# A GpSimd gather kernel: activations of the dot products read from PSUM banks instead of SBUF

## What was changed

The dots of a stage's first tile read the activations from PSUM banks 6 and 7, where ScalarE puts a copy: at once in the first stage, and in the later ones after the last add of the stage before has read those banks. Dots that stand before that add in VectorE's program, and the first two after it, still read `xe`. From the first V sum on the banks hold sums again. In the last stage the second tile's dots read a copy in banks 0 and 1. What used banks 6 and 7 in between moves: the transposes of the expert numbers go to bank 5, the turned rows of the first routing take banks 0 and 1 (one place instead of two), and their products banks 2 and 3.

```diff
--- before.py
+++ after.py
@@ -385,7 +385,7 @@
         y_out = ctx.enter_context(nc.semaphore("y_out"))

         x_ = lasting("ids_ready ids_bank idsT_ready ids_spun xe_ready spread_x u_free v_free gelu_ready weighed turned wT_ready "
-                     "band_zero band_ready acc_parts acc_read")
+                     "band_zero band_ready acc_parts acc_read placed")
         loaded = [ctx.enter_context(nc.semaphore(f"loaded{k}")) for k in range(SLOTS)] + [ctx.enter_context(nc.semaphore("loaded_moved"))]
         places = Places()

@@ -443,6 +443,11 @@
         ring = [span(slots, k * D, D) for k in range(SLOTS)]
         moved = [span(region_t, MT * TM - D, D), xe[:, 2, :]]
         ring += moved[0:1]
+
+        place = {"first": ps[:, 6:8, :].rearrange("p b n -> p (b n)"), "second": ps[:, 0:2, :].rearrange("p b n -> p (b n)")}
+        LAST = len(STAGES) - 1
+
+        summed = [0]

         def row_at(what, g):

@@ -855,6 +860,9 @@

             if s and g == 0:
                 pe.wait_ge(q.zero_set, 1)
+            if s:
+
+                pe.wait_ge(x_.idsT_ready, s)
             for j in range(16):
                 if j >= 3:
                     pe.wait_ge(q.wcol_ready[j % 3], 16 * (j // 3))
@@ -1432,22 +1440,24 @@

                 what = (0, crossed_all[i])
                 row = row_at(what, 0)
-                if i < 2:
-                    pe.wait_ge(*((q.q_ready, 16), (q.top_done, 16))[i])
+                if i == 0:
+                    pe.wait_ge(q.q_ready, 16)
                 else:
-                    pe.wait_ge(q.rows_copied, i - 1)
+                    pe.wait_ge(q.rows_copied, i)
                 pe.wait_ge(loaded[places.slot(what)], places.landed(what))
                 for c in range(KC):
-                    mm = nc.tensor.transpose(ps[:, 2 * (i % 2) + c // 4, c % 4 * P:c % 4 * P + P], row[:, c * P:(c + 1) * P], ident)
+                    mm = nc.tensor.transpose(ps[:, c // 4, c % 4 * P:c % 4 * P + P], row[:, c * P:(c + 1) * P], ident)
                 mm.then_inc(q.rows_turned, 1)

             def cross(i):

                 pe.wait_ge(q.rows_copied, i + 1)
+                if i == 0:
+                    pe.wait_ge(q.top_done, 16)
                 if i >= 2:
                     pe.wait_ge(x_.u_free, crossed_all[i - 2] + 1)
                 for c in range(KC):
-                    mm = nc.tensor.matmul(ps[:, (5, 7)[i % 2], 0:P], turned_rows[i % 2][:, c * P:(c + 1) * P], hT[:, c, tok(0)],
+                    mm = nc.tensor.matmul(ps[:, 2 + i % 2, 0:P], turned_rows[i % 2][:, c * P:(c + 1) * P], hT[:, c, tok(0)],
                                           start=(c == 0), stop=(c == KC - 1), skip_group_check=True)
                 mm.then_inc(q.cross_bank, 1)

@@ -1464,10 +1474,8 @@
             for due, kind, u, b in steps:
                 yield due
                 if kind == 0:
-                    if k.tile0:
-                        pe.wait_ge(x_.acc_read, k.tile0)
                     for a in range(2):
-                        mm = nc.tensor.transpose(ps[:, 6, tok(a)], eid_f[:, tok(a)], ident)
+                        mm = nc.tensor.transpose(ps[:, 5, tok(a)], eid_f[:, tok(a)], ident)
                     mm.then_inc(x_.ids_bank, 1)
                 else:
                     first, batches = k.first[u] + 4 * b, k.count[u] // 4
@@ -2417,23 +2425,33 @@
                         v.wait_ge(x_.ids_spun, k.l + 1)
                         V.tensor_copy(eidT[:, 2 * P:WIDTH[0]], eid_st)
                     v.wait_ge(x_.ids_bank, k.s + 1)
-                    V.tensor_copy(eidT[:, 0:2 * P], ps[:, 6, 0:2 * P]).then_inc(x_.idsT_ready, 1)
+                    V.tensor_copy(eidT[:, 0:2 * P], ps[:, 5, 0:2 * P]).then_inc(x_.idsT_ready, 1)
                 elif kind == 1:
                     r = (0, k.first[u] + m)
                     if m == 0:
                         v.wait_ge(x_.xe_ready, k.tile0 + u + 1)
                     if u == 2 and m == 0:
                         v.wait_ge(x_.spread_x, 48 * (k.l + 1))
+                    held = xe[:, u, :]
+                    if u == 0:
+
+                        summed[0] += 1
+                        if k.s == 0 or summed[0] > 2:
+                            held = place["first"]
+                            v.wait_ge(x_.placed, k.s + 1)
+                    elif k.s == LAST:
+                        held = place["second"]
+                        v.wait_ge(x_.placed, k.s + 2)
                     v.wait_ge(loaded[places.slot(r)], places.landed(r))
                     own = dots[:, u * P + m:u * P + m + 1] if u < 2 else dots_s[:, m:m + 1]
                     rows = row_at(r, k.g)
                     if k.s == u == 0 and m in crossed_all:
                         i_ = crossed_all.index(m)
                         v.wait_ge(route.cross_bank, i_ + 1)
-                        V.scalar_tensor_tensor(rows[:, 0:P], ps[:, (5, 7)[i_ % 2], 0:P], 1.0, ident, ALU.mult, ALU.mult,
+                        V.scalar_tensor_tensor(rows[:, 0:P], ps[:, 2 + i_ % 2, 0:P], 1.0, ident, ALU.mult, ALU.mult,
                                                accum_out=own).then_inc(x_.u_free, 1)
                     else:
-                        V.scalar_tensor_tensor(rows, rows, 1.0, xe[:, u, :], ALU.mult, ALU.mult, accum_out=own).then_inc(x_.u_free, 1)
+                        V.scalar_tensor_tensor(rows, rows, 1.0, held, ALU.mult, ALU.mult, accum_out=own).then_inc(x_.u_free, 1)
                 elif kind == 2:
                     tile = k.tile0 + u
                     v.wait_ge(x_.gelu_ready, tile + 1)
@@ -2447,9 +2465,11 @@
                         v.wait_ge(x_.wT_ready, tile)
                     V.transpose(blocks[:, 0:w.shape[1]], w).then_inc(x_.turned, 1)
                 elif kind == 3 and R.stop == P:
+                    summed[0] = 0 if u == k.n - 1 else -FOREVER
                     v.wait_ge(x_.v_free, k.last[u])
                     V.tensor_tensor(x[:, t, :], x[:, t, :], ps[:, 6:8, :].rearrange("p b n -> p (b n)"), ALU.add).then_inc(x_.acc_read, 1)
                 else:
+                    summed[0] = 0
                     v.wait_ge(x_.v_free, k.last[u])
                     for j in range(4):
                         part = ps[DEC * j:DEC * (j + 1), 6:8, :].rearrange("p b n -> p (b n)")
@@ -2911,7 +2931,7 @@
                     a.wait_ge(q.rows_turned, i + 1)
                     if i >= 2:
                         a.wait_ge(q.cross_bank, i - 1)
-                    A_.copy(turned_rows[i % 2], ps[:, 2 * (i % 2):2 * (i % 2) + 2, :].rearrange("p b n -> p (b n)")).then_inc(q.rows_copied, 1)
+                    A_.copy(turned_rows[i % 2], ps[:, 0:2, :].rearrange("p b n -> p (b n)")).then_inc(q.rows_copied, 1)

             for u in range(2):
                 for h in range(EH):
@@ -2934,12 +2954,23 @@
         def expert_weights(a, k):

             steps = sorted([(k.ahead if u == 2 else 0, 0, u, 0) for u in range(k.n)] + [(k.gelu[u], 1, u, 0) for u in range(k.n)] + [(k.spread[u], 2, u, 0) for u in range(k.n)]
-                           + [(due, 3, u, b) for u in range(k.n) for b, due in enumerate(k.band[u])])
+                           + [(due, 3, u, b) for u in range(k.n) for b, due in enumerate(k.band[u])]
+                           + [(0, 4, 0, 0)] * (k.s == 0) + [(k.add[-1] + LAG, 5, 0, 0)] * (k.s < LAST) + [(k.ahead, 6, 0, 0)] * (k.s == LAST))
             for due, kind, u, b in steps:
                 yield due
                 tile = k.tile0 + u
                 full = k.count[u] == P
-                if kind == 0:
+                if kind == 4:
+                    A_.copy(place["first"], xb[:, 0, :]).then_inc(x_.placed, 1)
+                elif kind == 5:
+
+                    a.wait_ge(x_.acc_read, k.tile0 + k.n)
+                    a.wait_ge(route.xb_ready, 1)
+                    A_.copy(place["first"], xb[:, 0, :]).then_inc(x_.placed, 1)
+                elif kind == 6:
+
+                    A_.copy(place["second"], xb[:, 1, :]).then_inc(x_.placed, 1)
+                elif kind == 0:
                     if k.row0:
                         a.wait_ge(x_.u_free, k.row0)
                     if u == 2 and k.row0:
```

## The program it belongs to

```python
def block(xb):                               # PEER, x already normalised
    q = (xb @ w_query).reshape(TOKEN_BLOCK, PEER_HEADS, 2, PEER_DKEY // 2)
    s = jnp.einsum('thpd,hpnd->thpn', q, sub_keys).astype(F32)
    s_top, i_top = lax.top_k(s, PEER_TOPK)
    ...
    best, sel = lax.top_k(cand.reshape(TOKEN_BLOCK, PEER_HEADS, PEER_TOPK * PEER_TOPK), PEER_TOPK)
    eidx = jnp.take_along_axis(cidx.reshape(TOKEN_BLOCK, PEER_HEADS, -1), sel, axis=-1)
    gate = jax.nn.softmax(best, axis=-1).reshape(TOKEN_BLOCK, PEER_HEADS * PEER_TOPK)
    act = jax.nn.gelu(jnp.einsum('td,ted->te', xb, expert_u[eidx]), approximate=False)
    return jnp.einsum('te,ted->td', gate.astype(xb.dtype) * act, expert_v[eidx])

def trunk_layer(x, ...):
    ...
    x = x + mixed
    x = x + peer(rms_norm(x, p['norm_ffn']), p['peer_w_query'], p['peer_sub_keys'],
                 p['peer_expert_u'], p['peer_expert_v'])
```

## The kernel as it stood

| | before |
|---|---|
| time, median of three runs | 3891.86 us (3879.85 to 3910.8) |
| span of the profiled execution | 3879.7 us |
| own time of the profiled execution | 3879.85 us |
| busy: TensorE / VectorE / ScalarE / GpSimd | 2398.6 / 2302.4 / 777.0 / 2403.4 us |
| indirect gathers of `expert_u` rows into slots on GpSimd | x1013, mean 1174 ns |
| indirect gathers of `expert_v` rows into slots on GpSimd | x1004, mean 1028 ns |
| dots on VectorE into slots, 128x1024 | x992, mean 1222 ns |
| adds of the V sums from PSUM to `x` on VectorE, 128x1024 | x8, mean 1215 ns |
| DMA over the span | 1273.70 MB, 328 GB/s |

### Its profile

How to read it: one execution, slowest core, us unless ns; L and a number is a source line. 1 busy time by engine, 2 the same in 40 slices (tenths; PEclk the granted TensorE clock), 3 DMA queues, 4 the chain that set the end, 5 groups by cost and what they waited for, 6 DMA issues and landing times. The chain is left out here.

```text
span 3879.7 us, 39970 instructions
## 1 busy us (share of the span) xinstructions
PE 2398.6 (62%) x13360; PEld 1519.6 (39%) x13360; DVE 2302.4 (59%) x5754; ACT 777.0 (20%) x2091; POOL 2403.4 (62%) x2180
## 2 busy tenths in 40 slices
PE   7877955785667837777578923765667840023355
PEld 6664745653424515545345503643424510000011
DVE  3464498767661378878651478867662368854400
ACT  3322124322021043222111032312021030000000
POOL 0000155777676667877675667877776667777776
PEclk9987977896878967978779956887878975565588
DMA  4101377999999998998999998999999999999999
GB/s 157 43 10 49 127 292 281 397 407 338 331 372 389 409 375 326 363 327 319 331 343 363 409 360 314 399 365 337 365 389 394 409 348 327 370 397 408 409 409 374
DMA packets 356415, 1273.70 MB, mean 328 GB/s; under 512 B 44698, under 2 KB 51930, under 8 KB 351476
## 3 DMA queue, kind: packets, MB, share of 16 engines
q0 software_dynamic: 313344, 1140.99, 77.1%
q1 hardware_dynamic: 42868, 130.17, 8.9%
HBM read 1265.91 MB, written 4.31 MB: 327 GB/s over the span
## 5 line engine op out<-in xcount | busy, mean ns | idle before, releaser
L3032 POOL DMA_INDIRECT slots<-in_peer_expert_u,table x1013 | 1189.3, 1174 | 901.3 <-DVE table L2335 469.4
L2436 DVE SCALAR_TENSOR_TENSOR slots<-slots,xe 128x1024 f32<-128x1024 f32 x992 | 1189.7, 1222 | 420.8 <-DMA slots<-in_peer_expert_u,table 394.4
L3032 POOL DMA_INDIRECT slots<-in_peer_expert_v,table x1004 | 1032.1, 1028 | 454.4 <-issue 286.9
L1484 PE MATMUL ps<-slots,band 128*32 128x512 f32 x4016 | 723.7, 794 | 730.2 <-DMA slots<-in_peer_expert_v,table 668.4
L1484 PEld LDWEIGHTS ps<-slots,band 128*32 128x32 f32 x4016 | 155.1, 131 | 1120.2 <-issue 1096.5
L1424 PE MATMUL ps<-region_h,region_w 128*128 128x288 f32 (+1 forms) x1024 | 253.9, 402 | 0.0
L904 PE MATMUL ps<-arena,region_h 128*128 128x256 f32 (+5 forms) x1120 | 242.8, 374 | 14.0 <-ACT region_t L2596 10.3
L866 PE MATMUL ps<-region_h,region_w 128*128 128x288 f32 (+1 forms) x1024 | 248.6, 400 | 1.6 <-DVE region_h L1532 1.6
L1424 PEld LDWEIGHTS ps<-region_h,region_w 128*128 128x128 f32 x1024 | 191.3, 192 | 80.4 <-issue 44.2
L2212 DVE MAX8 region_c<-ps 128x8 f32<-128x128 f32 x136 | 33.6, 288 | 309.0 <-PE ps L1409 203.4
L866 PEld LDWEIGHTS ps<-region_h,region_w 128*128 128x128 f32 x1024 | 199.1, 195 | 45.1 <-DVE region_h L1532 2.3
(11 more groups left out here) (481 smaller groups left out, 3659.1 us busy)
## 6 DMA issues: line engine op xcount, KB each, us to landing
region_w<-in_w_in SPq DMA_DIRECT2D x64, 512.0 KB, 6.8
region_w<-in_peer_w_query SPq DMA_DIRECT2D x64, 512.0 KB, 6.9
arena<-in_w_in SPq DMA_DIRECT2D x20, 1024.0 KB, 8.3
slots<-in_peer_expert_u,table POOLq DMA_INDIRECT x1013
slots<-in_peer_expert_v,table POOLq DMA_INDIRECT x1004
arena<-in_w_out SPq DMA_DIRECT2D x12, 1024.0 KB, 12.0
region_h<-in_w_out SPq DMA_DIRECT2D x4, 1024.0 KB, 7.7
region_v<-in_peer_sub_keys SPq DMA_DIRECT2D x8, 512.0 KB, 24.2
```

Of the source, the lines that this page charges most:

```text
L1484: mm = nc.tensor.matmul(ps[32 * j:32 * j + 32, 6 + half_, :], window(m % BAND, row), row_at((1, m), k.g)[:, half_ * 512:(half_ + 1) * 512] ...
L2436: V.scalar_tensor_tensor(rows, rows, 1.0, xe[:, u, :], ALU.mult, ALU.mult, accum_out=own).then_inc(x_.u_free, 1)
L3032: G.indirect_dma_start(row_at(what, k.g), None, rows, bass.IndirectOffsetOnAxis(ap=numbers, axis=0)).then_inc(loaded[slot], 16)
```

## Expected

The prediction took the DMA engines (409 GB/s, 1.28 us a fetch) and VectorE's unchanged work as the bounds. The last stage's 25 us plus 3 x 10 us for the earlier stages' starts made 55 us, giving 3837 us, range 3765 to 3885.

## On the chip

Faster: a run takes 1.3% less time than it did.

| | before | after |
|---|---|---|
| time, median | 3893.01 us (3879.85 to 3910.8, 4 runs) | 3844.74 us (3836.75 to 3851.62, 4 runs) |
| ratio to before | | 0.9873, 95% interval 0.9844 to 0.9902 |
| span of the profiled execution | 3879.7 us | 3834.7 us |
| last 128x1024 add of the first, second, third, fourth stage, start | 1377.9 / 2301.4 / 3137.1 / 3874.0 us | 1374.8 / 2294.9 / 3118.9 / 3829.0 us |

The kernel became faster by 1.27% (95% interval 0.98 to 1.56), 48 us between the medians. The first and the third stage also add the sums of a 32-token tile, some 40 us behind the add in the table.

A forecast was written before the change was run, and what follows sets the result against it.

The forecast's parts named there:

- the prediction's first step: Dots reading activations from PSUM stop holding GpSimd's fetches: 0.94 us each, as inside a PSUM add, instead of 1.99 us.
- The dots were no slower: VectorE's dots reading PSUM last as long as before: the 128x1024 add from PSUM averages 1.215 us, the dot 1.222.
- The last stage: predicted 25 us: First two 100 us stretches of the last stage: 24 fetches fewer than undisturbed, some 31 us, counted as 25 us.
- the cut: Last stage's gain lowered from some 31 us to 25 us, with VectorE 88% and 86% busy there.
- The starts of the first three stages: predicted 10 us each: Stages 1 to 3, at their starts: 3 x 10 us gained, most of it reaching the kernel's end.
- perhaps ten more: Third stage's start: ten more fetches fit beside the 52 issued, 12 us, with VectorE 90% busy.
- the way to a slower kernel: Bank waits and one-by-one turned rows cost some 10 us in each of four stages, only the tail gains: 3907 us; slower 0.07.

## Review

### Why the prediction was right

The prediction said 3837 us, 55 us less than before: dots that read PSUM no longer hold GpSimd's fetches, which gives 25 us in the last stage and 10 us at the start of each of the other three. Measured were 3844.74 us, 45 to 48 us less.

**The main cause: GpSimd's fetches are no longer held.** A dot whose rows and activations both lie in SBUF holds an indirect fetch that GpSimd starts while it runs, until that dot is nearly over: in the last stage of the kernel before, a fetch started 0.04 us into such a dot took 1.99 us instead of 0.94. With the activations in PSUM the fetch takes 0.94 us in the midst of dots that follow each other without a gap, and the mean of the `expert_u` fetches fell from 1174 to 1022 ns. The trace of the kernel after has both kinds of dot side by side. The 486 `expert_u` fetches that started during a dot reading PSUM took 939 ns on average, one of them more than 1 us; the 183 that started during a dot reading SBUF took 1368 ns, 109 of them more than 1 us.

This was the prediction's first step, taken from one fetch beside a short add that read PSUM, and it held for the dots. With every copy, wait and moved bank of the change kept, but the dots reading SBUF, the kernel took 1.0004 of the time of before (0.9977 to 1.0031) and the fetches a mean of 1186 ns. So it is the operand's place that gives the gain, and not the rest of the diff. Nor is it TensorE's clock: the mean granted clock was 0.789 in the profiled execution before, 0.797 after, and 0.781 with only the last stage's second tile back in SBUF, which took 3843.37 us.

The Trainium skill has a rule that fits, in "SBUF — State Buffer", section "Who interferes with whom": VectorE's second SBUF input comes through a read interface that GpSimd shares, so an instruction with two SBUF inputs contends with a GpSimd instruction that reads SBUF, and one with at most one SBUF input, outside the two-port modes, does not. The traces agree, 1.99 us against 0.94, if an indirect fetch counts as a GpSimd instruction that reads SBUF; that it behaves as one is shown by these runs.

**The dots were no slower.** The prediction took their length from the 128x1024 add out of PSUM (1215 ns). They measured 1217 ns, against 1222 from SBUF. The gain is thus not one of VectorE, which did nearly the same work: 2302.4 us busy before, 2289.4 after.

**The last stage: predicted 25 us.** It was reckoned as 24 missing fetches of 1.28 us in the first 200 us, 31 us, cut because VectorE was already 86 to 88% busy. Time from the third stage's last 128x1024 add to the kernel's last add, in the traces: 736.9 us before and 741.3 with all dots in SBUF; 710.1 after, 709.1 with the last second tile back in SBUF, and 711.0 with PSUM in the last stage alone. That is 29 us (739.1 to 710.1 in the means). VectorE did fill up, from 88% to 98% busy, and with 81 fetches in the 100 us from 3200 us the DMA was nearly full at 404 GB/s; both limits were reached at once, so the cut was not needed in full. Counted from that add, 250 us hold 162 and 158 fetches in the two kernels with SBUF there and 184, 182 and 184 in the three with PSUM; 23 fetches of 1.28 us are 30 us. By the times instead of the traces, PSUM in the last stage alone made the kernel 0.43% faster (0.24 to 0.62), 17 us (9 to 24), which is less than the predicted 25.

**The starts of the first three stages: predicted 10 us each.** When the last 128x1024 add of each stage began, in the five profiled executions:

| dots of the first three stages read | kernel | stage 1 | stage 2 | stage 3 |
|---|---|---|---|---|
| SBUF | before | 1377.9 | 2301.4 | 3137.1 |
| SBUF | all dots from SBUF | 1381.9 | 2312.7 | 3157.3 |
| SBUF | PSUM in the last stage alone | 1385.6 | 2314.2 | 3147.8 |
| PSUM | after | 1374.8 | 2294.9 | 3118.9 |
| PSUM | last second tile from SBUF | 1376.5 | 2297.0 | 3120.1 |
| difference of the means | | 6 | 13 | 28 |

So the stages gave about 6, 7 and 14 us: 28 in place of 30. That the sum comes so near is partly luck: the sizes differ where the prediction had them alike, and single executions with SBUF differ by up to 20 us at the third stage's end, so each share is known to some 10 us only. With the last stage's 29 the traces give 57 us, the times 45 to 48. Both profiled executions with PSUM were the fastest of their kernel, 7 to 8 us below its median, so the traces probably put the early stages too high. From the median of the kernel with PSUM in the last stage alone (3870.03 us) to that of the kernel after, the first tiles of the three earlier stages gave 25 us.

The gains of the second and the third stage go with the lead in fetches that each keeps. Fetches from the last 128x1024 add of the stage before, with SBUF (the kernels of the first three rows of the table) and with PSUM (the last two rows):

| | in 150 us, SBUF | in 150 us, PSUM | in 400 us, SBUF | in 400 us, PSUM |
|---|---|---|---|---|
| second stage | 83, 84, 82 | 92, 92 | 232, 228, 228 | 233, 233 |
| third stage | 86, 86, 85 | 97, 97 | 245, 242, 246 | 253, 253 |

Both stages lead by some ten fetches at first, as the prediction put it for the third ("perhaps ten more"). The third keeps most of its lead and the second loses more than half; why, no run shows. At 1.28 us a fetch the leads at 400 us are some 11 and 5 us, of 14 and 7 measured.

In the first stage the hold largely became another wait. The waits of GpSimd between 474 and 700 us, first of the kernel before, then of the kernel after (total us, times, longest):

```profile
POOL slots L3032 <- DVE slots L2436: 25.2, 10, 9.5
```

```profile
POOL slots L3063 <- DVE slots L2454: 48.6, 37, 10.4
```

In the 200 us from 500 us GpSimd spent 113.9 us on 96 fetches before and 94.5 us on 101 after: the fetches took some 20 us less and the waits 23 us more. VectorE also does the routing there, 87% busy, and a fetch that is issued sooner only waits sooner for the slot that the next dot must free.

**The costs, taken together, were nothing that can be measured.** The prediction named the wait for the banks behind the last add, the extra copies, and the single place for turned rows in the first routing as the way to a slower kernel. All of them are in the kernel with every dot in SBUF, at 1.0004 of the time of before (0.9977 to 1.0031). The single costs were not measured apart. In the trace of the kernel after, no instruction is listed as waiting for any of the five copies.

**The second tile's banks were not needed.** The prediction priced the last stage by its first 200 us, which are mostly the first tile. With the second tile's dots back in SBUF the kernel took 3843.37 us against 3844.74. VectorE is 47% busy there (the 100 us from 3500 us) and the DMA is full at 407 GB/s with either operand. So in this kernel held fetches cost time where dots stand back to back and the DMA is not full.

### What to carry to other kernels

When GpSimd issues DMA while VectorE works, look at the length of GpSimd's issue instructions: a spread between a floor (here 0.94 us) and that floor plus most of one VectorE instruction (here 1.99 us) is a sign that VectorE's instructions with two SBUF operands hold them. Moving one operand to PSUM is the test. Here it removed the hold at no cost in VectorE time (1217 ns a dot against 1222); it paid where VectorE ran such instructions back to back while the DMA was not full, so put scarce banks there. Price the gain by the next limit, here the DMA's 409 GB/s, VectorE's own busy time and the slots that wait for dots, and not by the time that GpSimd was held.

### What was not expected of the hardware

The hold works both ways, and the first 0.04 us of a dot all but decide it. In the kernel with all dots in SBUF, one fetch that started 0.04 us into a dot (at 3257.93 us) took 0.94 us, and the dot beside it 1.29 us instead of 1.21; another, also 0.04 us into its dot (at 3255.64 us), was held for 1.99 us. The trace of the kernel before has enough such pairs to sort them by how far into a dot reading SBUF the fetch started:

| fetch started, into the dot | fetches | took more than 1 us |
|---|---|---|
| under 0.04 us | 31 | 0 |
| 0.04 to 0.05 us | 86 | 82 |
| 0.05 to 1.00 us | 355 | 355 |

The dots beside the 31 took 1.25 to 1.30 us. With every dot back in SBUF and all else as in the kernel after, the three rows are 45, 75 and 393 fetches, of which 5, 73 and 393 took more than 1 us. A dot that lost to a fetch lost only some 0.08 us. This suggests that the fetch needs what it shares with VectorE for a small part of its 0.94 us. It is read from the traces; no run isolated it.
